# U and Q projections as three rounded passes, and block 4's threshold search moved to blocks 6 and 7

**Profiler page.** One profiled execution on the slowest core, in us unless ns is written; L12 is line 12 of the kernel. 1 busy time (PEld: TensorE's weight loads), 2 busy tenths in 40 slices (PEclk: granted clock), 3 DMA queues, 4 the chain that ended last, 5 costly groups with the idle time before them and its releaser, 6 DMA issues.

```text
span 1624.6 us, 25488 instructions
## 1 busy us (share of the span) xinstructions
PE 1554.4 (96%) x9345; PEld 1360.6 (84%) x9345; DVE 946.4 (58%) x2161; ACT 559.4 (34%) x1156; POOL 597.1 (37%) x546
## 2 busy tenths in 40 slices
PE   7998999979999988999999999999999999999997
PEld 4553466647997566999899899999999999999997
DVE  3215898897997665422536855554454555555546
ACT  2113364414423655322334514224223133242233
POOL 2101007365544321211121737336355264373450
PEclk9999999998898999999999999999999999999999
DMA  5531011033110001421011302102011021020103
GB/s 173 99 108 53 7 40 41 20 91 85 40 40 14 2 2 42 120 81 47 27 40 40 104 27 78 44 34 77 26 52 52 26 77 52 26 77 26 52 1 117
DMA packets 91041, 87.56 MB, mean 54 GB/s; under 512 B 17214, under 2 KB 81358, under 8 KB 90957
## 3 DMA queue, kind: packets, MB, share of 16 engines
q1 hardware_dynamic: 79591, 73.74, 14.8%
q0 software_dynamic: 3392, 9.97, 2.7%
q10 hardware_dynamic: 7982, 2.83, 0.7%
HBM read 78.30 MB, written 8.45 MB: 53 GB/s over the span
## 4 chain that ended last, share of the span: by engine, by line
PE 57%; DVE 1%; POOL 1%; issue 1%; ACT 0%; POOLq 0%; DVEq 0%
PE banks L1938 27%; PE banks L2035 15%; PE banks L108 13%; DVE yo L2512 0%; PE banks L1895 0%; PE banks L1876 0%; PE banks L2052 0%; POOL wL L2086 0%; ACT XH L2154 0%; POOL hnL_lo L2099 0%; DVE hnL_hi L2367 0%; POOL dL L2083 0%; POOL T4L L2099 0%; ACT sH L2147 0%; ACT resid L2151 0%
## 5 line engine op out<-in xcount | busy, mean ns | idle before, releaser
L2086 POOL TENSOR_TENSOR wL<-w_raw,wH 128x512 fp32r<-128x512 f32 x176 | 230.8, 1322 | 314.9 <-ACT wH L2197 313.8
L1938 PE MATMUL banks<-hnH,wH 128*128 128x344 f32 x704 | 225.8, 321 | 2.2 <-POOL wL L2086 0.8
L1938 PE MATMUL banks<-hnH,wL 128*128 128x344 f32 x704 | 224.7, 319 | 0.0
L2499 DVE TENSOR_TENSOR resid<-resid,banks 128x344 f32<-128x344 f32 x264 | 132.1, 512 | 96.7 <-PE banks L2035 96.7
L2035 PE MATMUL banks<-aH,dH 128*128 128x344 f32 x528 | 169.3, 321 | 0.0
L2035 PE MATMUL banks<-aH,dL 128*128 128x344 f32 x528 | 169.1, 320 | 0.0
L2035 PE MATMUL banks<-aL,dH 128*128 128x344 f32 x528 | 168.2, 319 | 0.0
L1391 DVE TENSOR_SCALAR_CACHE_REDUCE pta<-SC,thr 128x384 uint8<-128x384 f32 (+4 forms) x160 | 144.0, 930 | 2.2 <-POOL SC L867 0.2
L2197 ACT ACTIVATE wH<-w_raw 128x512 fp32r<-128x512 f32 x176 | 109.7, 627 | 73.1 <-PE banks L1938 40.4
L1938 PEld LDWEIGHTS banks<-hnH,wH 128*128 128x128 f32 x704 | 132.1, 188 | 3.2 <-issue 1.9
L1938 PEld LDWEIGHTS banks<-hnH,wL 128*128 128x128 f32 x704 | 132.3, 188 | 0.0
(11 more groups left out here) (393 smaller groups left out, 3522.7 us busy)
## 6 DMA issues: line engine op xcount, KB each, us to landing
w_raw<-in_w_gate_up_dram SPq DMA_DIRECT2D x22, 1024.0 KB, 5.0
d_raw<-in_w_down_dram SPq DMA_DIRECT2D x11, 1024.0 KB, 4.9
big<-in_w_in_dram SPq DMA_DIRECT2D x12, 512.0 KB, 3.9
W<-in_x_prompt_dram SPq DMA_DIRECT2D x8, 512.0 KB, 6.9
slab_raw<-in_w_in_dram SPq DMA_DIRECT2D x8, 512.0 KB, 4.1
x_nat<-in_x_prompt_dram SPq DMA_DIRECT2D x8, 512.0 KB, 3.7
slab_raw<-in_w_out_dram SPq DMA_DIRECT2D x8, 512.0 KB, 3.9
out_dram<-yo SPq DMA_DIRECT2D x8, 512.0 KB, 2.6
```

Source lines behind the costliest of these rows:

```text
L1938: last = mm(out, W_[w][s][:, i * P:(i + 1) * P], x_of(x)(i), start=start and i == 0 and j == 0, stop=stop and i == HALF - 1 and j == 2)
L2086: gp.tensor_tensor(wL[s].rearrange("p (k n) -> p k n", k=HALF), quadrant(x, *HOME[name]), f32(wH[s]).rearrange("p (k n) -> p k n", k=HALF) ...
L2499: V.tensor_tensor(resid[:, m, chunk(DOWN_ORDER[o])], resid[:, m, chunk(DOWN_ORDER[o])], ps[:, 4 + n % 4, 0:CH], ALU.add).then_inc(y_done, 1)
```

**Timings so far.**

| what | value |
|---|---|
| median of three executions | 1624.27 us (1621.79 to 1626.2) |
| the profiled execution: its own time, its span | 1626.26 us, 1624.6 us |
| TensorE matmul busy | 1554.4 us (96%), 9345 instructions |
| VectorE busy | 946.4 us (58%), 2161 instructions |
| ScalarE busy | 559.4 us (34%), 1156 instructions |
| GpSimd busy | 597.1 us (37%), 546 instructions |
| granted TensorE clock, mean | 0.984 of full speed |

**Computes.**

```python
def indexer_select(qi, wi, ki, q_pos, k_pos, n_top):
    s = jnp.einsum('bqhd,bld->bqhl', qi.astype(jnp.float32), ki.astype(jnp.float32)) * IDX_DIM ** -0.5
    w = wi.astype(jnp.float32) * IDX_HEADS ** -0.5
    score = jnp.einsum('bqh,bqhl->bql', w, jax.nn.relu(s))
    score = jnp.where((k_pos[None, :] <= q_pos[:, None])[None], score, -jnp.inf)
    return lax.top_k(score, n_top)[1]
...
        u, q, k, v, qi, ki, wi, gates = project_in(hp, ln1[l], w_in[l])
        a_pool = pool_mixer(u, 0, 0, pool_w[l], pool_scale[l])
        a_attn = prompt_sparse_attention(q, k, v, qi, ki, wi, rel_bias)
        kp.append(k); vp.append(v); kip.append(ki); pp.append(u[:, -POOL_BUF:])
        hp = merge_ffn(hp, a_pool, a_attn, gates, w_pool_proj[l], w_attn_proj[l], w_out[l], ln2[l], w_gate_up[l], w_down[l])
```

**Patch.** The U and Q projections take three fp32r passes instead of one plain float32 product. For this, each of the eight weight slabs is split in two halves of 512 columns (ScalarE rounds, GpSimd subtracts) into a ring of four pairs of buffers, and the activations are split in 24 units beside the indexer's scores. The low part takes the place of other data, so that small arrays move to the area "late", and after Q GpSimd adds the two parts up again, group by group, to restore the activations. Block 4 leaves the first search; blocks 4, 6 and 7 share the second one, with 4 of its rounds ahead of the sample tokens' list of keys, 4 behind the masks of blocks 2, 3 and 5 and the other 24 beside the gates, where block 4's mask follows too. Three small TensorE steps of the sample tokens' selection come beside the last Q slab instead of after it.

```diff
@@ -304,7 +296,23 @@
+            late, late_at = sb_at(ctx, "late", [P, 1792])
+            XLq = place("XLq", 0, [KD, TOK], F32R, Z_at)
...
+            HS = 4 * P
+            uw = place("uw", NG * UW, [8 * HS], F32R, UD_at)
+            qw_w, qw_p = place("qw_w", 0, [4 * HS], F32R, W_at), place("qw_p", 1024, [2 * HS], F32R, pta_at)
+            qw_i, qw_z = place("qw_i", 0, [HS], F32R, I_at), place("qw_z", 0, [HS], F32R, ZI_at)
+            u_ring = [uw[:, a * HS:a * HS + HS] for a in range(8)]
+            q_ring = [area[:, a * HS:a * HS + HS]
+                      for area, a in ((qw_w, 0), (qw_w, 1), (qw_p, 0), (qw_i, 0), (qw_w, 2), (qw_w, 3), (qw_p, 1), (qw_z, 0))]
...
@@ -381,11 +390,18 @@
             STEP = dict(ties=1, gone=8, ranked=12, one_hot=19, list=22, near=24, negmax=28, probs=32, new_prob=33)
             EARLY_ROUNDS = 23
-            ROUNDS_AHEAD = 5
+            ROUNDS_FIRST, ROUNDS_AHEAD = 4, 4
+            MASKS_BEFORE = {2: 1, 3: 2, 4: 4, 5: 4, 6: 5, 7: 6}
 
             PROJ = KD * NCH
             K_FROM = 11
             units = [(c, k) for ks in ((4, 5), (6, 7), (0, 1, 2, 3)) for c in range(NCH) for k in ks]
+            uq_units = [(c, k) for k in range(KD) for c in range(NCH)]
+
+            def half_slab(n, h):
+                ring = u_ring if n < U_ITEMS else q_ring
+                return ring[(2 * n + h) % 4], ring[4 + (2 * n + h) % 4]
+
...
@@ -564,15 +580,23 @@
 
 
-                def slab_chunk(x):
-                    n, c = divmod(x, NCH)
-                    if c == 0:
-                        pe.wait_ge(big_in[n % 2], 16 * (n // 2 + 1) if n < U_ITEMS else 32 + 32 * ((n - U_ITEMS) // 2 + 1))
-                    if x >= 6:
-                        pe.wait_ge(uq_evac, x - 5)
-                    for k in range(KD):
-                        last = mm(ps[:, x % 6, 0:CH], big[:, n % 2, k, :], hT[:, k, chunk(c)], start=k == 0, stop=k == KD - 1)
-                    last.then_inc(uq_ready, 1)
+                def half_product(n, h):
+                    pe.wait_ge(slab_lo, 2 * n + h + 1)
+                    hi, lo = half_slab(n, h)
+                    for c in range(NCH):
+                        x = NCH * n + c
+                        if h == 0 and x >= 6:
+                            pe.wait_ge(uq_evac, x - 5)
+                        if h == 0 and x == 2:
+                            pe.wait_ge(sidx_relu, 1)
+                        if h == 0 and x == 4:
+                            pe.wait_ge(scores_copied, 2)
+                        for k in range(4):
+                            for a, (w, v) in enumerate(((hi, XH), (hi, XLq), (lo, XH))):
+                                last = mm(ps[:, x % 6, 0:CH], w[:, k * P:(k + 1) * P], v[:, 4 * h + k, chunk(c)],
+                                          start=h == 0 and k == 0 and a == 0, stop=h == 1 and k == 3 and a == 2)
+                        if h == 1:
+                            last.then_inc(uq_ready, 1)
 
                 def join_sample_heads():
...
@@ -604,21 +638,27 @@
                         last = tr(ps[0:POOLBUF + NB, 7, g * P:(g + 1) * P], U[:, g, 16 + SEQ - POOLBUF:16 + TOK], ident[:, :])
...
 
-                for x in range(3 * (U_ITEMS + Q_ITEMS)):
-                    if x == 4:
-                        pe.wait_ge(ss_ready, 1)
-                    if x == 5:
+                for n in range(U_ITEMS + Q_ITEMS):
+                    if n == 0:
+                        pe.wait_ge(xh_done, 12)
+                    if n == 1:
+                        transpose_sample_scores()
+                    if n == 7:
+                        sum_sample_ties()
+                    half_product(n, 0)
+                    if n == 0:
+                        join_sample_heads()
+                        pe.wait_ge(xh_done, 24)
+                    if n == 1:
                         pe.wait_ge(bias_row, NBUCKETS)
                         tr(ps[:, 7, 0:32], R[0:32, P - 1:2 * P - 1], ident[0:32, 0:32]).then_inc(sm_made, 1)
-                    slab_chunk(x)
-                    if x == 1:
-                        join_sample_heads()
-                    if x == 2:
-                        transpose_sample_scores()
-                    if x == 3 * U_ITEMS:
+                    if n == U_ITEMS:
                         transpose_state()
                         transpose_last_u()
-
+                    if n == 7:
+                        sum_lanes()
+                    half_product(n, 1)
...
@@ -876,9 +905,25 @@
                     gp.tensor_tensor(zw[:, f * 32:(f + 1) * 32].rearrange("b (c h) -> b c h", c=NB),
                                      ident[0:NB, 0:NB].unsqueeze(2).to_broadcast([NB, NB, IH]),
                                      wiN[0:NB, NBLK, :].unsqueeze(1).to_broadcast([NB, NB, IH]), ALU.mult).then_inc(zw_made, 1)
+                def low_xq(u):
+                    c, k = uq_units[u]
+                    pool.wait_ge(split_hi, u + 1)
+                    gp.tensor_tensor(XLq[:, k, chunk(c)], hT[:, k, chunk(c)], f32(xq[u % 2]), ALU.subtract).then_inc(split_lo, 1)
+
+                def low_half(n, h):
+                    hi, lo = half_slab(n, h)
+                    pool.wait_ge(slab_hi, 2 * n + h + 1)
+                    gp.tensor_tensor(lo, raw[:, n % 2, h * HS:(h + 1) * HS], f32(hi), ALU.subtract).then_inc(slab_lo, 1)
+
                 for i in range(FIRST_TOPK, NBLK):
+                    for u in range(IH * (i - FIRST_TOPK), IH * (i - FIRST_TOPK + 1)):
+                        low_xq(u)
                     if i - FIRST_TOPK + 4 < NB:
                         load_kid(i - FIRST_TOPK + 4)
+                    if i == NBLK - 1:
+                        for n in range(2):
+                            for h in range(2):
+                                low_half(n, h)
                     hide_later_keys(i)
 
...
@@ -903,6 +948,9 @@
+                for n in range(2, 6):
+                    for h in range(2):
+                        low_half(n, h)
                 pool.wait_ge(uq_evac, 3 * U_ITEMS)
...
@@ -931,13 +979,28 @@
+                    if g in (1, 2):
+                        for h in range(2):
+                            low_half(5 + g, h)
+
+                def restore_x(k):
+                    gp.tensor_tensor(hT[:, k, :], f32(XH[:, k, :]), f32(XLq[:, k, :]), ALU.add).then_inc(restored, 1)
+
+                pool.wait_ge(uq_ready, 3 * (U_ITEMS + Q_ITEMS))
+                for k in range(5):
+                    restore_x(k)
                 pool.wait_ge(sm_step, STEP["list"])
                 for c in range(16):
+                    if c == 8:
+                        restore_x(5)
                     gp.indirect_dma_start(picked[:, c, :], None, k_keys, bass.IndirectOffsetOnAxis(list_i[:, c:c + 1], 0)).then_inc(k_in[c // 8], 16)
+
+                restore_x(6)
+                restore_x(7)
...
@@ -1071,13 +1134,36 @@
                     A(kidT[:, b % 2, :], flat(0), ACT.Copy).then_inc(kidT_evac, 1)
 
+                def high_xq(u):
+                    c, k = uq_units[u]
+                    if u >= 2:
+                        act.wait_ge(xh_done, u - 1)
+                    A(xq[u % 2], hT[:, k, chunk(c)], ACT.Copy).then_inc(split_hi, 1)
+
+                def keep_xq(u):
+                    c, k = uq_units[u]
+                    act.wait_ge(split_lo, u + 1)
+                    A(XH[:, k, chunk(c)], f32(xq[u % 2]), ACT.Copy).then_inc(xh_done, 1)
+
+                def high_half(n, h):
+                    act.wait_ge(big_in[n % 2], 16 * (n // 2 + 1) if n < U_ITEMS else 32 + 32 * ((n - U_ITEMS) // 2 + 1))
+                    if n == U_ITEMS:
+                        act.wait_ge(score_step, PROMPT_UNITS)
+                    A(half_slab(n, h)[0], raw[:, n % 2, h * HS:(h + 1) * HS], ACT.Copy).then_inc(slab_hi, 1)
+
                 copy_sample_queries()
                 for n in range(PROMPT_UNITS):
                     relu_scores(n)
+                    high_xq(n)
+                    if n:
+                        keep_xq(n - 1)
+                    if n >= PROMPT_UNITS - 4:
+                        high_half((n - PROMPT_UNITS + 4) // 2, n % 2)
                     if n == 1:
                         copy_spread_queries()
...
@@ -1118,6 +1204,9 @@
                     u_out(x)
+                    if x % NCH == NCH - 1:
+                        for h in range(2):
+                            high_half(x // NCH + 2, h)
...
@@ -1154,12 +1246,13 @@
                     c, k = units[u]
                     if u >= 2:
-                        act.wait_ge(xh_done, u - 1)
+                        act.wait_ge(xh_done, XS + u - 1)
+                    act.wait_ge(restored, k + 1)
                     A(x_hi[u % 2], hT[:, k, chunk(c)], ACT.Copy).then_inc(split_hi, 1)
...
@@ -1345,8 +1439,8 @@
-                col_of = {4: 1, 5: 2, 2: 3, 3: 4, 6: 5, 7: 6}
+                SAMPLE, SECOND = 0, slice(4, 7)
+                col_of = {5: 1, 2: 2, 3: 3, 4: 4, 6: 5, 7: 6}
                 BITS = 32
...
```

(95 more changed lines are left out.)

45 lines of the change are left out of this document (15 added, 30 removed).

**Effect.** The edit cost 1.8% of the run time.

The changed kernel takes 1653.48 us in the median of four executions (1651.99 to 1654.84); the kernel before took 1625.24 us in the same set (1621.79 to 1626.79). The ratio is 1.0177, 95% interval 1.0161 to 1.0194: slower by 28 us. The profiled execution's span grew from 1624.6 to 1650.2 us, by 25.6.

A forecast was written before the change was run, and what follows sets the result against it. VectorE's threshold searches were taken to bound the start of the attention: +15 us behind the restart at 391 us, about 5 us gained ahead of it and 2 us for splits sum to +12 us, 1636 us, range 1622 to 1649.

The forecast's parts named there:

- +15 us behind the resumption of the last search at 391 us: Last search: 24 rounds instead of 27 save 11 us, block 4's 24 counts add 21, its mask 5.
- 5 us of gain ahead of it: Shorter first search brings the 391 us restart forward only about 5 us, as sample tokens' gathers and softmax stand between.
- 2 us for the added splits: Added splits on ScalarE and GpSimd were to cost about 2 us in the indexer and in stalls.
- VectorE keeps the same counts in another place: Threshold searches on VectorE: no count goes away; 28 us leave the first search and return in the last.
- block 4's share of the early rounds (7 us): Of the 28 us returning in the last search, 7 us (8 rounds) fall ahead of 391 us.
- The first search's gain, 22 us forecast: First search loses 32 counts of 0.88 us, 28 us; ScalarE's own count and the update limit the gain to 22.
- The last rounds, +0.88 us each for block 4's count: Behind 391 us, 24 counts of block 4, priced at 0.88 us a count, add 21 us.
- TensorE's 19 us: U and Q projections on TensorE fall from 109 to 90 us, 19 us less, but the attention waits for VectorE.
- The forecast of 90 us for the three passes: The 192 U and Q products on TensorE as 576 fp32r passes of 0.156 us: 90 us.
- stand ready ahead of the attention: TensorE was to be idle ahead of the attention, which waits for VectorE.

**Why the prediction was wrong.**

**What set the outcome.** The kernel is 28 us slower because the sample tokens' softmax begins 25.8 us later, at 404.4 instead of 378.6 us: VectorE, which does most of the work ahead of it, got slower beside GpSimd's added work (19.7 us more busy time up to the attention for the same 897 instructions), and block 4's search, moved behind the first search, freed only 8.9 us there. The list of keys, the gathers and the softmax form one chain in front of the gates on TensorE and of the last search on VectorE, and what both engines have to do behind the softmax stays as long: the attention begins 130.2 us after it (129.0 before), and TensorE's last gate product 126.5 us after it (126.3 before). Of the 25.8 us, 20.6 arise ahead of the list: the first search begins 9.7 us late, becomes only 8.9 us shorter (214.8 to 302.5 us, before 205.1 to 301.7), and four rounds over blocks 4, 6 and 7 then run for 19.8 us (314.5 to 334.3) in front of the list. The other 5.2 us arise between list and softmax. That such a delay goes through to the end was shown in the kernel before: four of its rounds moved ahead of the list, with no work added, cost 12.2 us; the indexer's activation splits alone cost 15.1 us; the restoring adds alone 8.0 us.

**The direction was right, for the wrong place.** The prediction said +12 us and a range up to 1649; it was +28 and 1653.5. It put +15 us behind the resumption of the last search at 391 us, 5 us of gain ahead of it and 2 us for the added splits. Measured were +1.7 us behind the resumption (118.3 instead of 116.6 us to the attention) and +25.3 ahead of it.

**VectorE's own instructions became longer: the step that was priced at almost nothing.** The prediction reasoned that VectorE keeps the same counts in another place, and put about 2 us on the added splits in the indexer and in stalls. The number of VectorE's instructions up to the attention is indeed the same, 897, but it was busy 378.5 us with them instead of 358.9, 19.7 us longer, and idle 7.3 us more; these are the 27.0 us by which the attention comes later. (A longer instruction can fill a wait, so that the two parts are not separate causes.) GpSimd had 70 us more work ahead of the attention (243.1 instead of 172.6 us), from splits and restoring adds. That its work is what lengthens VectorE's was shown by adding it alone: with only the restoring adds in the kernel before, GpSimd worked 16.5 us longer and VectorE was busy 13.4 us longer with unchanged instructions. With the three passes but the old search VectorE was busy 31.3 us longer and idle 3.9 us less, so that all of that kernel's 23.4 us, and more, is in longer instructions. With plain float32 and the search moved it was the other way round: busy 7.6 us less, idle 24.5 us more.

**The order of work ahead of the list.** The forecast knew that gathers and softmax stand between the first search and the resumption, and counted block 4's share of the early rounds (7 us) as work that only changes places. It did not ask what stands behind them. They are put in front of the list, the start of the longest wait of this stretch. In the kernel before, with four two-block rounds moved so, VectorE's idle time ahead of the softmax grew from 3.4 to 16.7 us, and the kernel took 12.2 us longer. In the changed kernel it is not shown that the place of the rounds costs anything: with them moved behind all else the list came only 6.7 us earlier, as VectorE then waited 11.3 us for TensorE's pooling product, and the kernel took 1659.5 us, 6.0 more, as four more rounds then stood between softmax and attention.

**The first search's gain, 22 us forecast.** It was 8.9 us. The forecast had seen that ScalarE's own count is the next limit, but reckoned with busy times alone. Of the first 18 rounds, 2.40 us each before, 14 fell to about 1.9 us, but the three in which GpSimd split half slabs took 3.2 (in all 37.9 us instead of 43.2). The other 14, beside the pooling sums, fell from 3.8 to 3.6 in the mean. In the kernel with plain float32 and the search moved, where GpSimd has no splits, the gain was 2.8 us, and VectorE waited 17.2 us for ScalarE. There ScalarE evacuates the projections between its counts, in order, and so is tied to the pace of TensorE.

**The added splits, about 2 us forecast.** Besides the longer VectorE instructions they delayed the first search by 9.7 us. Two copies of about 0.49 us stand on ScalarE behind each of the 24 relus of the indexer, and TensorE's last score of the indexer began 8.0 us late (192.2 instead of 184.2 us), after waiting 3.7 us for ScalarE, and took 3.67 us instead of 1.93 at a lower clock:

```profile
184.15 1.93 PE L546 MATMUL banks<-W,ZI 128*64 128x512 f32 x4 [1.11 <-ACT W L1072]
```
```profile
192.19 3.67 PE L562 MATMUL banks<-W,ZI 128*64 128x512 f32 x4 [3.67 <-ACT W L1135]
```

The prediction gave no working for its 2 us, and did not ask who waits for ScalarE.

**The last rounds, +0.88 us each for block 4's count.** A round beside the gates grew from 3.65 to 4.03 us only (96.6 us for 24 rounds, 416.3 to 513.0). The threshold update of a round, first in the kernel before and then after, in the groups of lines from the resumption to the last mask:

```profile
L1365 DVE SCALAR_TENSOR_TENSOR thr<-rej,thr 128x2 int32<-128x2 int32 x26 | 21.4, 824 | 0.9
```
```profile
L1459 DVE SCALAR_TENSOR_TENSOR thr<-rej,thr 128x3 int32<-128x3 int32 x23 | 9.4, 407 | 0.8
```

It takes 0.16 us where GpSimd is quiet. The mean fell from 824 to 407 ns, and that pays for nearly half of the added count. A round's price can't be taken from its counts alone where another engine's instructions hold it up.

**TensorE's 19 us.** The forecast of 90 us for the three passes held for the pace (156 ns a pass) and was right to give the gain no weight. But the projections did not even become shorter: they took 121 us instead of 115. TensorE waited 14.7 us in them for the first search, as the sum of the ties now stands ahead of the last Q slab, and 3.8 us for GpSimd; and after its wait of 3.7 us for the relu the clock granted was 0.55 of full speed from 190 to 200 us, mostly the lower of its two levels (1.2 and 2.4 GHz), and 0.84 in the next 10, where it had been full before. So TensorE did not stand ready ahead of the attention, as forecast, but came as late as VectorE: the last gate product began at 530.9 us instead of 504.9.

**Which half of the change it is.** Both. The three passes with the old search cost 23.4 us and the new search in plain float32 15.3 us; their sum, 38.7, is more than the 28.2 of the whole: the delays cover each other. How the 28.2 us divide exactly between the halves therefore has no single answer; the runs fix only each half alone. The place of the tie step ahead of the last Q slab was not tried by itself; with plain float32 and the search moved TensorE waited 11.8 us there.

**What to carry to other kernels.**

When GpSimd gets more work beside a full VectorE, price it as longer VectorE instructions and not by GpSimd's idle time: here 16.5 us of adds cost VectorE 13.4 us of busy time and the kernel 8.0. Find the one long wait of a stretch (here the gathers of the listed keys), and ask of each moved piece of work whether it now stands in front of or behind what starts that wait, and what it then stands in front of; four rounds cost 12 us when they went from behind to in front in one kernel, and four rounds cost 6 us when they went the other way, to the end of the queue, in the other. Taking work from one of two engines that meet in every round gains only the distance to the other one, and if that engine also serves a third in order, less. Price an added copy by who waits for the engine it is put on, not by that engine's idle share.

**What the runs showed of the hardware.**

Some VectorE instructions are held up while a GpSimd instruction runs. The following one has two inputs in SBUF and takes 1.02 us in the kernel before. In the timeline of the changed kernel it starts half a microsecond ahead of two restoring adds of GpSimd, while GpSimd still issues a gather, and ends 0.8 us behind them (VectorE, then GpSimd):

```profile
376.43 6.06 DVE L1480 SCALAR_TENSOR_TENSOR pta<-pta,tie_at 128x768 f32<-128x768 f32 x1
```
```profile
376.96 4.70 POOL L987 TENSOR_TENSOR hT<-XH,XLq 128x1032 f32<-128x1032 f32 x2
```

By the Trainium skill's page "SBUF — State Buffer", section "SBUF: two separate sides", VectorE with two SBUF inputs and a GpSimd instruction that reads SBUF, as these adds do, take a common pair of ports as an exclusive lock for a whole instruction, and the other "fully blocks". This trace agrees that VectorE is blocked: 6.06 us for an instruction of 1.02, with GpSimd's adds ending at 381.7 us and it at 382.5. It was held through both adds, though it had started ahead of them. That is not always so: with the restoring adds alone in the kernel before, the same line on 128x640, 0.88 us otherwise, took 3.15 us (from 357.2) beside two adds (357.8 to 362.2) and ended 1.8 us ahead of them. Nor is every instruction held up: while five adds ran from 317.7 to 329.5 us in the changed kernel, the counts, which read one array of scores, took 0.88, 1.14 and 1.27 us as elsewhere, and two of the small updates between them 2.21 and 2.28 us instead of 0.16.

What was not expected is how much the stall depends on the rhythm: the threshold update, of 0.16 us, took 0.82 us a time in two-block rounds and 0.41 in three-block rounds beside the same gates. The runs do not show why the longer round meets GpSimd less often.
